# Two modulation groups share one PSUM bank, one copy, one set of transposes and one bias addition

## The chip, the cores and the metric

The kernel runs on one core of a Trainium2 chip. Its time is the device time of one execution in microseconds (us); the times compared here are medians of several executions.

## The reference

The reference is one step of a two-layer trunk with 128 prompt tokens and 128 sample tokens of width 2048, all in fp32. Each layer computes its own modulation: the silu of two condition vectors (`c_ctx` for the prompt, `c` for the samples) is multiplied with a 2048 x 12288 matrix and a bias is added. That gives six vectors of 2048 for each stream: shift, scale and gate of the mixer, and shift, scale and gate of the feed-forward.

```
mod = silu(c) @ w_mod[l] + b_mod[l]          # six vectors of 2048
h   = rms(x) * g * (1 + scale) + shift
x   = x + gate * mixer(h)                    # layer 0: attention, layer 1: mLSTM and latent attention
x   = x + gate2 * conv_ffn(modulated rms(x))
```

Of the 608 MB that the kernel moves, the two modulation matrices are 201 MB (384 loads of 512 KB).

## The kernel before, in words

**Slabs.** Weights come in slabs of 512 KB, 256 rows by 512 columns, through eight slots of the buffer `raw` (SyncE issues the loads). Two sorts pass through the same slots. An *own* slab belongs to a layer's projections: ScalarE rounds it to `w_hi` (`split_hi`, L461), VectorE makes the rest `w_lo` (`split_lo`, L468), and TensorE multiplies it with the tokens in 24 products of 256 columns (L597 to L599). A *mod* slab belongs to the modulation: TensorE streams the raw fp32 slab past 32 columns of `cond` (L558), of which only two, the two condition vectors, are not zero.

**Groups.** Eight mod slabs make a group of 512 modulation values. The sixteen chunks of 128 rows go in turn to four quads of 32 partitions of one PSUM bank (128 x 512), so that each quad holds a quarter of the sum in its first two rows. Behind the group ScalarE copies the bank to SBUF (`copy_mod_rows`, L566), TensorE transposes the four 128 x 128 blocks back into the same bank (`turn_mod`, L574), and VectorE adds the four quads and the bias (`add_mod_bias`, L583 and L585), which raises the semaphore `mod_done`. There are 48 groups, 24 for each layer.

**Stages.** The program is a list of `Phase` objects, in this order: a first stage of 8 groups alone (loop of four iterations of two groups), the even layer's input projection with 8 groups beside 72 own slabs, its two output projections (`out_b`, `out_a`) with 2 groups each, the feed-forward up-projection of layer 0 with 22 groups in 11 iterations (`up` 2, `up_end` 9), then, after the down-projection, `odd_qk` with 4 groups in 2 iterations and `odd_vo` with 2. In a stage with both sorts the slabs alternate four by four. An iteration of the up stage therefore has 32 positions: own slabs at 0 to 3, 8 to 11, 16 to 19 and 24 to 27, and mod batches at 4 to 7, 12 to 15, 20 to 23 and 28 to 31. The first group ends at position 15, the second at 31.

**Order on each engine.** Every engine runs its own list in program order. `placed` puts a piece so many positions behind the end of a group: the copy at the end itself, the transposes two positions later, behind that own slab's products, the addition three positions later. So the second group of an iteration ends at 31, is transposed behind own slab 1 of the next iteration, and is added on VectorE at its position 2. There VectorE has already done, of the next iteration, the split of own slabs 8 and 9 (splits run four own slabs ahead) and the product of the two halves of the feed-forward (L1067). The next mod batch is at position 4.

**Banks.** `mod_bank` alternates between banks 4 and 5, except where bank 5 is taken (`even_in`, `out_b`). In `mod_products` the first product of a group waits until enough additions are done:

```
if k == 0:
    wait(pe, mod_done.sem, f.mod_group(i, j) - (0 if f.one_bank or ... else 1))
```

With two banks the first product waits for the group before the last one, with one bank for the last one.

**Loads.** `sp_stream` fixes the order of the loads; own slabs are drawn ahead of mod slabs where possible. A slot is loaded again once its slab has been split (own) or multiplied (mod).

Of the kernel before, what the change touches and what calls it, by code (L numbers as in the profile page):

```python
# [54 lines left out]
LEAD_COLUMNS = 48  # L55
MOD_GROUPS = 6 * D // SLABW
# [106 lines left out]
class Tally:  # L163


    def __init__(self, sem):
        self.sem, self.base = sem, 0
# [14 lines left out]
class Phase:  # L182
# [5 lines left out]
    def __init__(self, load, iters, groups, per_group, mods=0, iter0=0, by_halves=True, one_bank=False, after_one_bank=False):  # L188
        self.load, self.iters, self.groups, self.per_group, self.mods, self.iter0 = \
            load, iters, groups, per_group, mods, iter0  # L190
        self.one_bank, self.after_one_bank = one_bank, after_one_bank
# [10 lines left out]
        self.mod_ends = [self.seq.index(("mod", j, MOD_SLABS - 1)) for j in range(mods)]  # L202
# [30 lines left out]
    def mod_bank(self, j):  # L233

        return MOD_BANK if self.one_bank else MOD_BANK + j % 2
# [43 lines left out]
def trunk(nc, ins, outs):  # L279
    ctx = ExitStack()  # L280
    with ctx:
# [15 lines left out]
        cond = sb("cond", [P, KD, QUAD])  # L297
        mod_rows = sb("mod_rows", [P, 2, SLABW])
        mod_sums = sb("mod_sums", [P, GROUP, 2])
# [81 lines left out]
        def ukv_load(sp, slot, i, g, k):  # L381
# [6 lines left out]
            "mod": Phase(None, 4, 0, 0, mods=2),  # L388
            "even_in": Phase(plain(ins["even_w_in"], 0, 9), 1, 9, KS, mods=8, one_bank=True),
            ("out_b", 0): Phase(half_rows(ins["even_w_out"], KS // 2), 1, 4, KS // 2, mods=2, one_bank=True),  # L390
            ("out_a", 0): Phase(half_rows(ins["even_w_out"], 0), 1, 4, KS // 2, mods=2, after_one_bank=True),
# [106 lines left out]
        def placed(f, pieces, mod_pieces):  # L498

            return [(end + d, piece, g)  # L500
                    for ends, all_ in ((f.ends, pieces), (f.mod_ends, mod_pieces))
                    for g, end in enumerate(ends) for d, piece in enumerate(all_) if piece is not None]
# [19 lines left out]
        def product_stream(pe, f, slab_products, left, beside=None, mod_steps=()):  # L522
            also = [lambda i, j, one=one: one(pe, f, i, j) for one in mod_steps] or [None]
            places = placed(f, [], [None, *also, lambda i, j: turn_mod(pe, f, i, j)])
# [37 lines left out]
        def copy_mod_rows(act, f, i, j):  # L562
            n = f.mod_group(i, j)
            act.wait_ge(mod_used.sem, f.mod_slab(i, MOD_SLABS * j + MOD_SLABS - 1) + 1)
            wait(act, rows_turned.sem, n - 1)
            act.activation(mod_rows[:, j % 2, :], banks[:, f.mod_bank(j), :], ACT.Copy).then_inc(rows_out.sem, 1)  # L566

        def turn_mod(pe, f, i, j):
            n = f.mod_group(i, j)
            if f.mod0 == 0 and isinstance(i, int) and i == 0 and j == 0:  # L570
# [6 lines left out]
        def add_mod_bias(dve, f, i, j):  # L577
            dve.wait_ge(rows_turned.sem, f.mod_group(i, j) + 1)
            l, tile = mod_columns(f, i, j)
            bias = par[:, PCOL["b_mod"] + l * 6 * KD:PCOL["b_mod"] + (l + 1) * 6 * KD]  # L580
            quads = banks[:, f.mod_bank(j), :].rearrange("p (t q s) -> p t s q", t=GROUP, q=QUADS)
            wait(dve, mod_done.sem, f.mod_group(i, j))
            dve.tensor_reduce(mod_sums[:], quads[:, :, 0:2], X_AXIS, ALU.add).then_inc(mod_summed.sem, 1)  # L583
            dve.wait_ge(mod_summed.sem, f.mod_group(i, j) + 1)
            dve.tensor_tensor(mod[:, l, tiles_at(tile, GROUP), :], mod_sums[:],  # L585
                              over(bias[:, tiles_at(tile, GROUP)], 2), ALU.add).then_inc(mod_done.sem, 1)
# [45 lines left out]
        with ExitStack() as scope:  # L632
# [5 lines left out]
            with nc.Block() as block:  # L638
# [6 lines left out]
                def _(act):  # L645
# [8 lines left out]
                    act.activation(cond[:, :, 0:2], par[:, PCOL["c_ctx"]:PCOL["c_ctx"] + 2 * KD]  # L654
# [148 lines left out]
        def project(phases, operands, act_pieces, dve_pieces, moving=(None, None, None, None), products=None,  # L803
# [44 lines left out]
            with nc.Block() as block:  # L848
# [12 lines left out]
                def _(act):  # L861
                    left, held = [], []
                    hold = phases[-1].next is not None and phases[-1].seq[-1][0] == "own"
                    for n, f in enumerate(phases):
                        if n == 0 and "act_first" in before:
                            before["act_first"](act)
                        if n == start:
                            for _, call in left:
# [3 lines left out]
                        left = split_stream(act, f, split_hi, placed(f, bound(act, f, act_pieces[n]),  # L872
                                                              bound(act, f, [copy_mod_rows, *mod_steps("act")])),
# [9 lines left out]
                def _(dve):  # L883
                    left, held = [], []
                    hold = phases[-1].next is not None and phases[-1].seq[-1][0] == "own"
                    for n, f in enumerate(phases):
                        if n == 0 and "dve_first" in before:
                            before["dve_first"](dve)
                        if n == start:
                            for _, call in left:  # L890
# [4 lines left out]
                                                              bound(dve, f, [None, *(mod_steps("dve") or [None]), None, add_mod_bias])),  # L895
# [254 lines left out]
        def even_layer(l):  # L1150
# [5 lines left out]
            with ExitStack() as scope:  # L1156
# [431 lines left out]
                def at_last_mod(one):  # L1588
                    return lambda eng, f, i, j: one(eng) if f is fm and isinstance(i, int) and i == fm.iters - 1 and j == 0 \
                        else None  # L1590

                squares_over()
                norm = norm_before(l, 0, xs, qkv[:, 0:KD], spread=fm.iters * fm.mods,
# [890 lines left out]
```

## Time and profile before

| what | value |
|---|---|
| median of three executions | 2729.6 us (2729.39, 2729.6, 2735.47) |
| span of the profiled execution (first to last instruction) | 2737.4 us |
| TensorE busy | 2603.3 us, 95% |
| VectorE busy, ScalarE busy | 1492.6 us, 1306.1 us |
| mean granted TensorE clock | 0.974 of full |
| DMA, bytes and mean rate | 608 MB, 222 GB/s |

The page of the profile gives no other time of the profiled execution than its span, which is 0.3% above the median. A timeline row has the start in us from the first instruction, the duration in us, the engine, the line of the kernel, the operation and its tiles, and how many instructions are merged in it; in square brackets stands the idle time just before it and what ended it. PE is TensorE's matmul, PEld its weight load, which runs beside it. DVE is VectorE, ACT ScalarE. The granted clock is 1.00 at 2.4 GHz and 0.50 at 1.2 GHz.

### The profile page before, as it was taken

To read this page: it belongs to the slowest core of one execution; us is meant where nothing else is said; L and a number is where in the kernel's file an instruction comes from. 1 tells how busy PE (TensorE), PEld (TensorE's weight loads), DVE (VectorE), ACT (ScalarE), POOL (GpSimd) and SP (SyncE) were. 2 spreads that over 40 slices of the span, in tenths; PEclk is the share of its full clock that TensorE was granted. 3 is DMA by queue.
4 is the path that set the end of the run, shared out by engine and by line. 5 is a ranking of instruction groups with operands and counts; after the bars stand their busy time and mean duration, and the time that the engine had idled before them with its cause. 6 is when DMAs were issued, how large, how long until landed. Compare 5 with 4: busy or idle time off the path is not lost. (4 is left out here: it accounts for less than half of the span.)

```text
span 2737.4 us, 52685 instructions
## 1 busy us (share of the span) xinstructions
PE 2603.3 (95%) x20922; PEld 2366.9 (86%) x20922; DVE 1492.6 (55%) x2018; ACT 1306.1 (48%) x1819; POOL 11.9 (0%) x20
## 2 busy tenths in 40 slices
PE   6899999989999999999999999789899999999998
PEld 1488988778888888899998889788899999999997
DVE  1335445554555455466775445544765655567776
ACT  1433444364444344456555444233565555556563
POOL 0000000000000000000000000000000000000000
PEclk9999999999999999999999999699999999999999
DMA  9886555668887788864645875132455555555553
GB/s 389 335 315 235 204 210 166 250 242 303 310 305 302 290 305 295 321 247 159 220 151 166 303 293 202 51 123 93 146 186 185 187 187 184 185 188 188 185 179 108
DMA packets 170070, 608.42 MB, mean 222 GB/s; under 512 B 18688, under 2 KB 25152, under 8 KB 169648
## 3 DMA queue, kind: packets, MB, share of 16 engines
q1 hardware_dynamic: 168624, 600.33, 61.8%
q10 hardware_dynamic: 512, 2.97, 0.3%
q8 instruction: 119, 1.95, 0.3%
q0 software_dynamic: 768, 2.79, 0.3%
q14 instruction: 47, 0.39, 0.0%
HBM read 601.38 MB, written 4.63 MB: 221 GB/s over the span
## 5 line engine op out<-in xcount | busy, mean ns | idle before, releaser
L468 DVE TENSOR_TENSOR w_lo<-raw,w_hi 128x1024 fp32r<-128x1024 f32 x756 | 924.7, 1225 | 1022.6 <-ACT w_hi L461 1017.1
L461 ACT ACTIVATE w_hi<-raw 128x1024 fp32r<-128x1024 f32 x756 | 798.7, 1058 | 1091.3 <-PE banks L599 850.3
L597 PE MATMUL banks<-xs_ffn,w_hi 128*128 128x256 f32 x4224 | 1189.6, 282 | 5.9 <-DVE xs_ffn L753 5.6
L599 PE MATMUL banks<-xs_ffn,w_lo 128*128 128x256 f32 x4224 | 1184.1, 280 | 0.0
L598 PE MATMUL banks<-xs_ffn,w_hi 128*128 128x256 f32 x4224 | 1178.1, 279 | 0.0
L597 PEld LDWEIGHTS banks<-xs_ffn,w_hi 128*128 128x128 f32 x4224 | 795.9, 188 | 43.8 <-issue 35.4
L598 PEld LDWEIGHTS banks<-xs_ffn,w_hi 128*128 128x128 f32 x4224 | 796.0, 188 | 0.0
L599 PEld LDWEIGHTS banks<-xs_ffn,w_lo 128*128 128x128 f32 x4224 | 795.2, 188 | 0.0
L558 PE MATMUL banks<-raw,cond 128*32 128x512 f32 x1536 | 242.4, 611 | 31.2 <-DMA raw<-in_w_mod 19.3
L597 PE MATMUL banks<-xs_even,w_hi 128*128 128x256 f32 x832 | 244.6, 294 | 13.8 <-DVE xs_even L1530 7.0
L598 PE MATMUL banks<-xs_even,w_hi 128*128 128x256 f32 x832 | 235.6, 283 | 0.0
L599 PE MATMUL banks<-xs_even,w_lo 128*128 128x256 f32 x832 | 235.3, 283 | 0.0
L597 PEld LDWEIGHTS banks<-xs_even,w_hi 128*128 128x128 f32 x832 | 160.2, 193 | 38.8 <-issue 28.4
L597 PE MATMUL banks<-xs_odd,w_hi 128*128 128x256 f32 (+2 forms) x640 | 182.6, 285 | 2.5 <-DVE xs_odd L753 2.4
L558 PEld LDWEIGHTS banks<-raw,cond 128*32 128x32 f32 x1536 | 44.8, 109 | 160.2 <-DMA raw<-in_w_mod 91.2
L599 PE MATMUL banks<-xs_odd,w_lo 128*128 128x256 f32 (+2 forms) x640 | 180.0, 281 | 0.0
L598 PE MATMUL banks<-xs_odd,w_hi 128*128 128x256 f32 (+2 forms) x640 | 179.9, 281 | 0.0
L598 PEld LDWEIGHTS banks<-xs_even,w_hi 128*128 128x128 f32 x832 | 160.2, 193 | 1.0 <-issue 1.0
L599 PEld LDWEIGHTS banks<-xs_even,w_lo 128*128 128x128 f32 x832 | 159.8, 192 | 0.0
L1031 DVE SCALAR_TENSOR_TENSOR y<-u,par,y 128x254 f32<-128x254 f32 x352 | 146.3, 478 | 20.8 <-ACT y L1018 18.2
L597 PEld LDWEIGHTS banks<-xs_odd,w_hi 128*128 128x128 f32 (+2 forms) x640 | 119.3, 186 | 13.4 <-issue 8.1
L1089 DVE TENSOR_TENSOR xs_ffn<-acts,xs_ffn 128x512 fp32r<-128x512 f32 x176 | 120.5, 685 | 0.0
(305 smaller groups left out, 2107.8 us busy)
## 6 DMA issues: line engine op xcount, KB each, us to landing
raw<-in_w_mod SPq DMA_DIRECT2D x384, 512.0 KB, 6.7
raw<-in_ffn_w_up SPq DMA_DIRECT2D x352, 512.0 KB, 3.6
raw<-in_ffn_w_down SPq DMA_DIRECT2D x176, 512.0 KB, 4.2
raw<-in_even_w_in SPq DMA_DIRECT2D x72, 512.0 KB, 4.2
raw<-in_odd_w_in SPq DMA_DIRECT2D x64, 512.0 KB, 6.7
raw<-in_even_w_out SPq DMA_DIRECT2D x32, 512.0 KB, 5.1
raw<-in_odd_w_out SPq DMA_DIRECT2D x32, 512.0 KB, 3.4
raw<-in_odd_w_tail SPq DMA_DIRECT2D x8, 448.0 KB, 4.0
```

What stands on the lines that cost most here:

```text
L461: act.activation(w_hi[:, o % SPLIT], raw[:, s % RAW], ACT.Copy).then_inc(hi_done.sem, 1)
L468: dve.tensor_tensor(w_lo[:, o % SPLIT], raw[:, s % RAW], w_hi[:, o % SPLIT].bitcast(F32), ALU.subtract).then_inc(lo_done.sem, 1)
L558: mm = pe.matmul(banks[quad:quad + QUAD, f.mod_bank(j), :], cond[:, n, :], raw[:, s % RAW, c, :], start=n < QUADS, stop=n >= KD - QUADS)
L597: pe.matmul(made, hi, x_hi, start=start and not second, stop=False, skip_group_check=second)
L598: pe.matmul(made, hi, x_lo, start=False, stop=False, skip_group_check=second)
L599: return pe.matmul(made, lo, x_hi, start=False, stop=stop, skip_group_check=second)
L1031: added = dve.scalar_tensor_tensor(yt, ut, weight(f, i, g, which, t), yt, ALU.mult, ALU.add)
L1089: dve.tensor_tensor(xs[:, slot_of(s), NT:2 * NT], acts[:, chunk0(s):chunk0(s) + CHUNKS], xs[:, slot_of(s), 0:NT].bitcast(F32), ALU.subtrac ...
```

## The change

Two consecutive groups become a pair, which lives in one bank. `cond` is widened from 32 to 34 columns with the condition vectors in columns 2 and 3. The first group of a pair takes columns 2 to 33, so that its sums land in rows 0 and 1 of every quad; the second takes columns 0 to 31, so its sums land in rows 2 and 3, and adds zeros to the rows of the first. Copy, transposes and bias addition run once for each pair, behind its second group; the addition sums four rows instead of two. The bank alternates in the first stage only; everywhere else each pair uses bank 4 and waits for the addition of the pair before. The first stage becomes one iteration of eight groups, written out. The three steps of the first inverse norm, which stood behind a group of its last iteration, are put at the same position of the stage.

```
-            "mod": Phase(None, 4, 0, 0, mods=2),
-            "even_in": Phase(plain(ins["even_w_in"], 0, 9), 1, 9, KS, mods=8, one_bank=True),
+            "mod": Phase(None, 1, 0, 0, mods=8, two_banks=True),
+            "even_in": Phase(plain(ins["even_w_in"], 0, 9), 1, 9, KS, mods=8),
...
-        self.mod_ends = [self.seq.index(("mod", j, MOD_SLABS - 1)) for j in range(mods)]
+        self.mod_ends = [self.seq.index(("mod", j, MOD_SLABS - 1)) for j in range(PAIR - 1, mods, PAIR)]
...
+    def pair(self, i, p):
+        return self.mod0 // PAIR + i * (self.mods // PAIR) + p
+
+    def mod_bank(self, p):
+        return MOD_BANK + (p % 2 if self.two_banks else 0)
...
         def mod_products(pe, f, i, s, j, k):
-            if k == 0:
-                wait(pe, mod_done.sem, f.mod_group(i, j) - (0 if f.one_bank or f.after_one_bank and j == 0 else 1))
+            p, second = j // PAIR, j % PAIR
+            if k == 0 and not second:
+                wait(pe, mod_done.sem, f.pair(i, p) - (1 if f.two_banks else 0))
+            columns = slice(2 - 2 * second, 2 - 2 * second + QUAD)
             for c in range(CHUNKS):
                 n = CHUNKS * k + c
                 quad = QUAD * (n % QUADS)
-                mm = pe.matmul(banks[quad:quad + QUAD, f.mod_bank(j), :], cond[:, n, :], raw[:, s % RAW, c, :],
-                               start=n < QUADS, stop=n >= KD - QUADS)
+                mm = pe.matmul(banks[quad:quad + QUAD, f.mod_bank(p), :], cond[:, n, columns], raw[:, s % RAW, c, :],
+                               start=n < QUADS and not second, stop=n >= KD - QUADS and bool(second))
...
-        def turn_mod(pe, f, i, j):
+        def turn_mod(pe, f, i, p):
+            n = f.pair(i, p)
...
             pe.wait_ge(rows_out.sem, n + 1)
             for t in range(GROUP):
-                mm = pe.transpose(banks[:, f.mod_bank(j), P * t:P * t + P], mod_rows[:, j % 2, P * t:P * t + P], ident)
+                mm = pe.transpose(banks[:, f.mod_bank(p), P * t:P * t + P], mod_rows[:, P * t:P * t + P], ident)
...
+            dve.tensor_reduce(mod_sums[:], quads[:, :, 0:2 * PAIR], X_AXIS, ALU.add).then_inc(mod_summed.sem, 1)
+            dve.wait_ge(mod_summed.sem, n + 1)
+            tiles = tiles_at(tile, GROUP * PAIR)
+            dve.tensor_tensor(columns[:, tiles, :].rearrange("p (v t) c -> p v t c", v=PAIR),
+                              mod_sums[:].rearrange("p t (v c) -> p v t c", v=PAIR),
+                              over(bias[:, tiles].rearrange("p (v t) -> p v t", v=PAIR), 2), ALU.add
+                              ).then_inc(mod_done.sem, 1)
```

## Rows read from the trace of the kernel before

**Rows 1.** The page's first part: each engine's busy time, share of the span, instructions.

```profile
PE 2603.3 (95%) x20922; PEld 2366.9 (86%) x20922; DVE 1492.6 (55%) x2018; ACT 1306.1 (48%) x1819; POOL 11.9 (0%) x20
```

**Rows 2.** Lines 574 and 583: duration in ns (least, median, most), first and last start.

```profile
L574 PE MATMUL banks<-const,mod_rows x192: 270/272/473, 30.7 to 1663.8; 128*128 128x128 f32 x192
...
L583 DVE TENSOR_REDUCE mod_sums<-banks x48: 180/184/193, 31.3 to 1666.0; 128x8 f32<-128x32 f32 x48
```

**Rows 3.** Busy time by stretch, first stage: PE, PEld, DVE, ACT, POOL, clock, DMA, GB/s.

```profile
40.00:60.00 20.00, 16.57 (x70) 3.00 (x68) 0.72 (x4) 1.03 (x2) 0.00 (x0) 1.00 1.03 409
```

**Rows 4.** Timeline of weight loads, up stage: where mod batches start.

```profile
611.59 0.16 PEld L558 LDWEIGHTS banks<-raw,cond 128*32 128x32 f32 x8
...
638.54 0.16 PEld L558 LDWEIGHTS banks<-raw,cond 128*32 128x32 f32 x8
...
667.78 0.16 PEld L558 LDWEIGHTS banks<-raw,cond 128*32 128x32 f32 x8
...
681.04 0.16 PEld L558 LDWEIGHTS banks<-raw,cond 128*32 128x32 f32 x8
...
694.74 0.16 PEld L558 LDWEIGHTS banks<-raw,cond 128*32 128x32 f32 x8
...
707.99 0.16 PEld L558 LDWEIGHTS banks<-raw,cond 128*32 128x32 f32 x8
...
709.87 0.14 PEld L558 LDWEIGHTS banks<-raw,cond 128*32 128x32 f32 x4 [0.88 <-DMA raw<-in_w_mod]
...
1141.20 0.16 PEld L558 LDWEIGHTS banks<-raw,cond 128*32 128x32 f32 x8
...
1170.78 0.16 PEld L558 LDWEIGHTS banks<-raw,cond 128*32 128x32 f32 x8
```

**Rows 5.** Timelines of ScalarE and VectorE, up stage: from a landing to the addition.

```profile
691.50 1.06 ACT L461 ACTIVATE w_hi<-raw 128x1024 fp32r<-128x1024 f32 x1 [4.62 <-DMA raw<-in_ffn_w_up]
...
692.60 1.23 DVE L468 TENSOR_TENSOR w_lo<-raw,w_hi 128x1024 fp32r<-128x1024 f32 x1 [2.80 <-ACT w_hi L461]
...
696.23 0.17 DVE L585 TENSOR_TENSOR mod<-mod_sums,par 128x8 f32<-128x8 f32 x1
...
641.68 0.17 DVE L585 TENSOR_TENSOR mod<-mod_sums,par 128x8 f32<-128x8 f32 x1
...
1143.84 0.17 DVE L585 TENSOR_TENSOR mod<-mod_sums,par 128x8 f32<-128x8 f32 x1
```

**Rows 6.** Timelines, even input stage: an addition and the next mod batch.

```profile
145.89 0.17 DVE L585 TENSOR_TENSOR mod<-mod_sums,par 128x8 f32<-128x8 f32 x1
...
149.31 0.16 PEld L558 LDWEIGHTS banks<-raw,cond 128*32 128x32 f32 x8
```

**Rows 7.** Timelines, odd stage: an addition and the mod batches around it.

```profile
1557.37 0.16 PEld L558 LDWEIGHTS banks<-raw,cond 128*32 128x32 f32 x8
...
1559.22 0.17 DVE L585 TENSOR_TENSOR mod<-mod_sums,par 128x8 f32<-128x8 f32 x1
...
1586.09 0.16 PEld L558 LDWEIGHTS banks<-raw,cond 128*32 128x32 f32 x8
```

**Rows 8.** TensorE's timeline: first matmuls after three spells of idleness.

```profile
421.71 0.36 PE L597 MATMUL banks<-xs_even,w_hi 128*128 128x256 f32 x1 [2.30 <-DVE xs_even L1530]
...
1829.60 0.55 PE L597 MATMUL banks<-xs_out1a,w_hi 128*128 128x256 f32 x1 [3.66 <-DVE vt L1932]
...
1853.58 0.38 PE L1999 MATMUL banks<-dg_odd,lat 128*128 128x128 f32 x1 [2.51 <-DVE dg_odd L1988]
```

**Rows 9.** Busy time by stretch, behind those spells, and over the up stage.

```profile
422.50:425.90 3.40, 3.40 (x18) 3.40 (x17) 0.00 (x0) 0.00 (x0) 0.00 (x0) 0.50 0.20 80
...
1828.80:1835.60 6.80, 6.00 (x27) 5.80 (x28) 3.55 (x5) 0.44 (x1) 0.00 (x0) 0.50 0.24 77
1853.60:1857.00 3.40, 3.40 (x29) 3.40 (x30) 1.83 (x3) 1.51 (x5) 0.00 (x0) 1.00 0.17 33
...
600.00:1190.00 590.00, 586.18 (x4823) 505.32 (x4823) 293.60 (x393) 265.23 (x333) 0.00 (x0) 1.00 0.80 300
```

More of the change, by code:

```diff
@@ L55 @@
 LEAD_COLUMNS = 48
+PAIR = 2
 MOD_GROUPS = 6 * D // SLABW
@@ L496, in split_stream, with placed @@
             return left_over(f, places)
-        def placed(f, pieces, mod_pieces):
+        def placed(f, pieces, mod_pieces, beside=()):
             return [(end + d, piece, g)
                     for ends, all_ in ((f.ends, pieces), (f.mod_ends, mod_pieces))
-                    for g, end in enumerate(ends) for d, piece in enumerate(all_) if piece is not None]
+                    for g, end in enumerate(ends) for d, piece in enumerate(all_) if piece is not None
+                    ] + [(f.slabs - MOD_SLABS, piece, 0) for piece in beside if f.mods and not f.groups]
         def run_pieces(f, places, i, s, first, left=()):
@@ L522, in product_stream @@
         def product_stream(pe, f, slab_products, left, beside=None, mod_steps=()):
-            also = [lambda i, j, one=one: one(pe, f, i, j) for one in mod_steps] or [None]
-            places = placed(f, [], [None, *also, lambda i, j: turn_mod(pe, f, i, j)])
+            places = placed(f, [], [None, None, lambda i, p: turn_mod(pe, f, i, p)],
+                            [lambda i, p, one=one: one(pe) for one in mod_steps])
             def body(i, first, last):
@@ L573, in turn_mod, with add_mod_bias @@
             for t in range(GROUP):
-                mm = pe.transpose(banks[:, f.mod_bank(j), P * t:P * t + P], mod_rows[:, j % 2, P * t:P * t + P], ident)
+                mm = pe.transpose(banks[:, f.mod_bank(p), P * t:P * t + P], mod_rows[:, P * t:P * t + P], ident)
             mm.then_inc(rows_turned.sem, 1)
-        def add_mod_bias(dve, f, i, j):
-            dve.wait_ge(rows_turned.sem, f.mod_group(i, j) + 1)
-            l, tile = mod_columns(f, i, j)
-            bias = par[:, PCOL["b_mod"] + l * 6 * KD:PCOL["b_mod"] + (l + 1) * 6 * KD]
[L581 to L586, printed above, removed]
+        def add_mod_bias(dve, f, i, p):
+            n = f.pair(i, p)
+            dve.wait_ge(rows_turned.sem, n + 1)
+            l = f.mod0 // MOD_GROUPS
+            tile = GROUP * (PAIR * n - l * MOD_GROUPS)
+            bias = par[:, PCOL["b_mod"] + l * 6 * KD:PCOL["b_mod"] + (l + 1) * 6 * KD]
+            columns = mod[:, l]
+            quads = banks[:, f.mod_bank(p), :].rearrange("p (t q s) -> p t s q", t=GROUP, q=QUADS)
+            wait(dve, mod_done.sem, n)
+            dve.tensor_reduce(mod_sums[:], quads[:, :, 0:2 * PAIR], X_AXIS, ALU.add).then_inc(mod_summed.sem, 1)
[5 more added lines that the diff above has]
+                              ).then_inc(mod_done.sem, 1)
         def tiles_at(n, k):
@@ L1586, in first_folds @@
                             fold_half(dve, first_sq, q, n, back=8)
-                def at_last_mod(one):
-                    return lambda eng, f, i, j: one(eng) if f is fm and isinstance(i, int) and i == fm.iters - 1 and j == 0 \
-                        else None
                 squares_over()
-                norm = norm_before(l, 0, xs, qkv[:, 0:KD], spread=fm.iters * fm.mods,
+                norm = norm_before(l, 0, xs, qkv[:, 0:KD], spread=fm.mods // PAIR,
                                    between=(lambda act, b: split_hi(act, fe, 0, b), lambda dve, b: split_lo(dve, fe, 0, b)))
```

41 lines of the change are left out of this document (20 added, 21 removed).

## Prediction

> **What bounds the kernel now.** I began with the page's first part: TensorE is busy 95% of the span and no other engine more than 55% [rows 1]. So a microsecond taken from TensorE's list is worth one, unless TensorE waits at that place anyway. Then I looked for such places stage by stage. In the first stage the DMA moves 409 GB/s with all its engines busy, and TensorE takes each slab as it lands [rows 3]: there nothing on an engine counts. In the up stage, where 11 of the 24 pairs lie, TensorE never rests long, and the granted clock is 1.00 throughout [rows 9]. I put its mod batches side by side [rows 4]. From the batch at 667.78 to that at 681.04 are 13.26 us, with no transposes between; from there to 694.74 are 13.70, with one set; to 707.99 again 13.25. Four batches and two sets make 53.92 us for an iteration without a stall. But ten iterations, from the batch at position 20 (611.59) to the same one at 1170.78, take 559.19 us: 20.0 more. Each iteration thus stalls 2.0 us on average. The timeline puts them at the batch at positions 12 to 15, on landings of `w_mod`, as at 709.87 [rows 4]. Last I followed VectorE through one iteration [rows 5]: own slab 8 lands only at 691.50, its split on VectorE begins at 692.60, and the bias addition, which stands behind two splits and the 1.2 us product in VectorE's list, runs at 696.23.
>
> **What is removed.** 24 of 48 copies, sets of transposes and additions. The 272 ns of one transpose [rows 2] are mostly overlap; what a set costs TensorE is the difference of the batch distances, 13.70 - 13.26 = 0.44 us [rows 4], and it contains the set's waits. Four of the 24 sets lie in the DMA-paced first stage and are worth nothing there [rows 3]. Twenty remain: 4 beside the even input, 2 beside its outputs, 11 in the up stage, 3 in the odd stages. 20 x 0.44 = 8.8 us less. In the up stage the set that goes is the first group's, which stands behind the stall at 12 to 15 and before the batch at 20, so the stall doesn't swallow it. The copies on ScalarE and the additions on VectorE lie beside TensorE's products and give nothing by themselves.
>
> The Trainium skill ("TensorE: Matmul & The Clock Gate", Part 4: PE-mode transpose) gives some 275 ns for one 128 x 128 transpose in a kernel. Four of them would be 1.1 us and twenty sets 22 us, an estimate from that page. The durations agree with it, the batch distances don't: in a stream of products the four overlap. The sum goes by the distances.
>
> **What is added: a wait.** In the up stage the banks alternated, so the first product of a group needed only the addition before the last one. Now all pairs use bank 4, and the batch at position 4 needs the addition of the pair that ended at 31. That is the one at 696.23 + 0.17 = 696.40, while TensorE comes to the batch at 694.74: 1.66 us late [rows 4, 5]. The ten such places of the up stage, the first with 641.85 against 638.54 and the last with 1144.01 against 1141.20 [rows 4, 5], are late by 3.31, 1.66, 3.34, 2.64, 3.06, 3.06, 1.86, 2.72, 2.80 and 2.81 us, 27.3 in all; with 0.1 for the signal and the longer reduction, 28.3. Behind the waiting product stand TensorE's own slabs 8 to 11 and through them everything. VectorE can't be sooner: it waits for ScalarE's split, that for slab 8's landing, and this load is issued behind four mod loads that wait for the batch at 28.
>
> The lateness takes the place of the stall at 12 to 15. The loads of that batch are released by the splits of slabs 8 to 11, which wait for landings and not for the new stall, so they land when they did, and TensorE, coming later, finds them there. At each of the ten places the new wait is longer than the old stall; net 28.3 - 20.0 = 8.3 us more. In the odd stage one place waits 2.0 + 0.1 us (1559.39 against 1557.37) and had stalled 28.72 - 26.96 = 1.8 in that iteration [rows 7]: 0.3. A second one costs between nothing and 0.8; I take 0.4. Together 9.0 us.
>
> Elsewhere the wait costs nothing. The even stages had one bank before, and there the addition ends 3.2 us ahead of the next batch (146.06 against 149.31) [rows 6]. The Trainium skill ("PSUM — Partial Sum Buffer", Summary: rules for kernel authors) advises a different bank for what is read while matmuls run, which speaks against this change. By this rule alone every stage with one bank would be at risk; the trace says that only the stages are where the addition comes late.
>
> **What the wait does to the clock.** The new stall is one idle spell of 1.6 to 3.3 us, where the old one was spread over single slabs, each with products between. The trace has eight spells between 1.8 and 2.7 us with the clock full before. Six were followed by a granted clock of 0.50, that is 1.2 instead of 2.4 GHz, for about 3.4 us, as behind the 2.30 us at 421.71; two were not, as behind the 2.51 us at 1853.58 [rows 8, 9]. The three spells between 3.1 and 3.7 us all were, one with 6.8 us of half clock [rows 8, 9]. With eleven new spells (ten and one) I expect eight drops. A stretch of 3.4 us at half clock does 1.7 us of work and costs 1.7; part of it can fall into the spell itself, so I take 1.4 each: 11.2 us. The bounds are none (0) and eleven times 3.4 us (37).
>
> **The rest.** The reduction sums four rows instead of two; it took 184 ns [rows 2], and on the two chains where it stands alone before a norm it can cost at most that once more: 0 to 0.4 us, counted 0.1. Unequal column offsets in `cond`, no `start` in the second group, and a first stage written out instead of looped are not in the trace. The weight loads of the mod products leave 0.3 us of 0.43 idle, the DMA covers the first stage; I bound them by 1 us to both sides and count nothing.
>
> **Sum.** -8.8 + 9.0 + 11.2 + 0.1 = +11.5 us on the profiled execution's 2737.4, which is 2748.9; nothing else of this execution is known than its span, 0.3% above the median. The same difference on the median: 2729.6 + 11.5 = 2741.1 us.
>
> **The rivals.**
>
> *The wait comes, the clock holds.* Two of eight spells did no harm, and in the first stage the gaps between landings leave it at 1.00 [rows 3]. Then -8.8 + 9.0 + 0.1: 2730 us.
>
> *The other side: the addition is done in time.* Then only the removed transposes count: 2729.6 - 8.8 = 2720.8. It decides at the landing of own slab 8: this would have to come 1.7 to 3.3 us sooner after the batch at 28 than now, or VectorE would have to do the addition before the splits. For it speaks that its input, the transposed bank, is ready behind TensorE's own slab 1; against it VectorE's order, which the change leaves as it is [rows 5].
>
> *The clock stays low longer.* If each of the eleven spells costs 6.8 us of half clock, as one in the trace did [rows 9], 37 instead of 11: 2767 us.
>
> *A set of transposes is worth 1.1 us.* If TensorE really gave the four one after another, by their durations [rows 2], 20 x 1.1 = 22 would go instead of 8.8, and the rest of the forecast stands: 2728 us. The batch distances speak against it. This is what the skill's page would make of it.
>
> **How the numbers follow.** Forecast 55%, at 2741 with a range of its own of 2732 to 2753 (five to eleven drops at 1 to 1.7 us, waits up to 3 us off); clock holds 22%; addition in time 12%; clock low longer 6%; costlier transposes 5%. A measurement can tell about 0.3% from no change, here 8.2 us. Slower than 2737.8: most of the forecast (0.44) and the long drops, with a little of the second: 0.51. Faster than 2721.4: half of the third and small parts of others: 0.11. Between: 0.38. The range leaves out the long drops and half of the case on the other side: 2721 to 2754.
>
> **What would show it.** In the profile after, L574 should have 96 matmuls, and the batches from 20 to 28 should still be 13.26 us apart, those from 16 on without a set between. At position 4 of the up stage TensorE's weight load should show an idle time of 1.6 to 3.4 us that the bias addition on VectorE ended, and the waits on `w_mod` at 12 to 15 should be all but gone. Behind those spells the row of the granted clock should fall below 1.00 in the up stage. If the idle time at position 4 is missing, the term of the wait is wrong; if it is there with the clock at 1.00, the term of the clock; if the stall at 12 to 15 stays beside it, the exchange of the two is wrong and the result is slower still.

## The result, and the profile after

The changed kernel takes 2710.7 us (median of 2703.22, 2710.12, 2711.28 and 2714.22) against 2729.57: a ratio of 0.9924, 95% interval 0.9902 to 0.9945. The forecast was 2741.0 with a range from 2721 to 2754, so it is wrong in sign and misses by 30 us. The profiled execution is the one of 2703.22 us (span 2701.4, mean granted clock 0.970). Executions over 1.5% above the fastest of the same kernel are left out below: one of e3's (2740.91 us) and two of e18's (2742.73 and 2750.16).

I looked first whether the forecast's steps took place. They did. These are the page's first part after (answering to [rows 1]), and of the view by line the transposes and the reduction ([rows 2]):

```profile
PE 2538.4 (94%) x20826; PEld 2308.7 (85%) x20826; DVE 1483.9 (55%) x1970; ACT 1292.2 (48%) x1795; POOL 11.7 (0%) x20
...
L583 PE MATMUL banks<-const,mod_rows x96: 270/272/421, 40.6 to 1657.3; 128*128 128x128 f32 x96
...
L595 DVE TENSOR_REDUCE mod_sums<-banks x24: 214/218/225, 41.3 to 1659.4; 128x16 f32<-128x64 f32 x24
```

96 transposes instead of 192, 24 reductions instead of 48, each 34 ns longer. Next the waits of the mod products' weight loads over the up stage, in the kernel before and then after. The first line gives duration and number; below it stands what ended the idle time before them, with us and times:

```profile
L558 PEld LDWEIGHTS banks<-raw,cond x656: 106/109/110, 611.6 to 1171.7; 128*32 128x32 f32 x164
its engine sat idle before it (us, times) until:
  DMA raw<-in_w_mod: 24.1, 25
  issue: 19.2, 64
```

```profile
L567 PEld LDWEIGHTS banks<-raw,cond x656: 105/110/178, 607.7 to 1173.0; 128*32 128x32 f32 x164
its engine sat idle before it (us, times) until:
  issue: 54.2, 92
```

The stalls on `w_mod` at positions 12 to 15 are gone, all of them. In their place stands the wait at position 4. TensorE's own rows show it with its releaser. Here are two of the ten places from the timeline after, and the sum from the view by line (the last part is the idle time before the line and what ended it):

```profile
691.10 1.92 PE L567 MATMUL banks<-raw,cond 128*32 128x512 f32 x16 [1.88 <-DVE mod L598]
...
1086.83 0.64 PE L567 MATMUL banks<-raw,cond 128*32 128x512 f32 x4 [2.79 <-DVE mod L598]
...
L567 PE MATMUL banks<-raw,cond 128*32 128x512 f32 x1536 | 235.3, 632 | 59.9 <-DVE mod L598 30.9 <-DMA raw<-in_w_mod 17.4 <-PEq L653 11.4
```

30.9 us behind the bias addition: ten spells of 1.88 to 3.49 us in the up stage, 27.0 in all (forecast 28.3), and 2.53 and 1.42 us in the odd projection. Behind six of the ten and behind the first of the odd ones the clock fell. Busy time by stretch (PE, PEld, DVE, ACT, POOL, then clock, DMA share, GB/s), behind one spell and over the up stage ([rows 9]):

```profile
746.20:749.60 3.40, 3.40 (x16) 0.61 (x15) 2.15 (x2) 0.00 (x0) 0.00 (x0) 0.50 0.78 210
...
600.00:1190.00 590.00, 563.03 (x4740) 491.65 (x4740) 285.76 (x363) 255.98 (x317) 0.00 (x0) 0.98 0.81 297
```

The clock fell to 1.2 GHz seven times where I expected eight. What a drop costs is read from the distance from one mod batch's weight loads to the next: 14.64 us behind a drop, 12.96 us without one:

```profile
746.08 0.19 PEld L567 LDWEIGHTS banks<-raw,cond 128*32 128x32 f32 x8 [2.46 <-issue]
...
760.72 0.16 PEld L567 LDWEIGHTS banks<-raw,cond 128*32 128x32 f32 x8
```

```profile
662.78 0.16 PEld L567 LDWEIGHTS banks<-raw,cond 128*32 128x32 f32 x8
...
675.74 0.16 PEld L567 LDWEIGHTS banks<-raw,cond 128*32 128x32 f32 x8
```

So each drop costs some 1.6 us. Everything in the sum was there, and yet the kernel is faster.

The time came from stages that the change doesn't touch. The number of TensorE's instructions in 100 us, of the layer-0 down stage and of the layer-1 feed-forward, tells it; first before, then after:

```profile
1300.00:1400.00 100.00, 100.00 (x859) 1.00 0.62 209
2100.00:2200.00 100.00, 100.00 (x851) 1.00 0.56 184
```

```profile
1300.00:1400.00 100.00, 100.00 (x885) 1.00 0.64 215
2100.00:2200.00 100.00, 100.00 (x885) 1.00 0.58 193
```

(These rows count two or three instructions that began ahead of the stretch; below I give the counts without them: 857 and 849 before, 883, or 882, in both stages after.) TensorE is busy all the time in both, at full clock, on the same instructions; only the products' spacing differs: 100 us by the count gives 116.7 and 117.8 ns before, 113.3 ns after. The layer-1 feed-forward is 27 us shorter by it and the down stage 7.

What had the change to do with them? It changes sizes: `cond` goes from 2048 to 2176 bytes a partition, `mod_rows` from 4096 to 2048, `mod_sums` from 32 to 64. What is allocated behind them, and that is every buffer of the stages, lies 1888 bytes lower. The moving operand `xs` of the feed-forward begins at byte 161344 instead of 163232; the split weights `w_hi` and `w_lo`, allocated ahead of the three, stay at 49280 and 65664.

### The profile page after: what moved, and what is told of

Its sections match the earlier page's. It is cut to its first block and busy times, and to the rows that moved or that the text cites. A ratio compares the mean times of both kernels' runs of the same rounds, so it can differ in the third digit from the quotient of the medians.

```text
span 2701.4 us, 52181 instructions
## 1 busy us (share of the span) xinstructions
PE 2538.4 (94%) x20826; PEld 2308.7 (85%) x20826; DVE 1483.9 (55%) x1970; ACT 1292.2 (48%) x1795; POOL 11.7 (0%) x20
## 5 line engine op out<-in xcount | busy, mean ns | idle before, releaser
L614 PE MATMUL banks<-xs_ffn,w_lo 128*128 128x256 f32 x4224 | 1171.4, 277 | 0.0
L567 PE MATMUL banks<-raw,cond 128*32 128x512 f32 x1536 | 235.3, 632 | 59.9 <-DVE mod L598 30.9
```

Of the source, the lines that this page charges most:

```text
L567: mm = pe.matmul(banks[quad:quad + QUAD, f.mod_bank(p), :], cond[:, n, columns], raw[:, s % RAW, c, :], start=n < QUADS and not second, st ...
L614: return pe.matmul(made, lo, x_hi, start=False, stop=stop, skip_group_check=second)
```

## The experiments

### The address apart from the pairing: e1, e2 and e3

e1 is the changed kernel with an unused tensor that puts the later buffers back:

```
         mod_sums = sb("mod_sums", [P, GROUP, 2 * PAIR])
+        pad = sb("pad", [P, 472])
         lam = sb("lam", [P, 1])
```

> The changed kernel with an unused tensor of 1888 bytes a partition behind mod_sums, so that every tensor allocated after it (lam, sums, the stages' xs, qkv, acts) lies where the kernel before has it; not an instruction differs. Address theory (the products' spacing of 113.3 ns after against 116.7 to 117.8 ns before comes from where the moving operands lie in SBUF): the spacing goes back to 116.7 to 117.8 ns in both feed-forward stages and the time rises by 19 to 38 us, to 2730 to 2748 us, slower than the kernel before by up to 0.7%. Phase theory (the stream locks into a spacing by how it starts) and code theory (by where the instructions lie): the spacing stays near 113 ns and the time within 2703 to 2714 us. Run-to-run theory (each execution draws its spacing): the times scatter over 2703 to 2735 us with no bond to the kernel.

e2 is the kernel before, moved to the changed kernel's addresses. It has one buffer for the copied rows instead of two, so each copy also waits for the transposes of the group before:

```
-        mod_rows = sb("mod_rows", [P, 2, SLABW])
+        mod_rows = sb("mod_rows", [P, 1, SLABW])
         mod_sums = sb("mod_sums", [P, GROUP, 2])
+        pad = sb("pad", [P, 40])
         lam = sb("lam", [P, 1])
...
-            wait(act, rows_turned.sem, n - 1)
-            act.activation(mod_rows[:, j % 2, :], banks[:, f.mod_bank(j), :], ACT.Copy).then_inc(rows_out.sem, 1)
+            wait(act, rows_turned.sem, n)
+            act.activation(mod_rows[:, 0, :], banks[:, f.mod_bank(j), :], ACT.Copy).then_inc(rows_out.sem, 1)
```

> The kernel before with mod_rows cut to one buffer (2048 bytes less a partition) and an unused tensor of 160 bytes behind mod_sums, so that every later tensor lies where the changed kernel has it; the modulation works as before, each copy of rows now also waits for the transposes of the group before, over 10 us earlier. Address theory: the products go to 113.3 ns in the stages from 1200 us on and the time falls by 19 to 38 us, to 2692 to 2711 us, with nothing paired. Phase and code theory: spacing 116.7 to 117.8 ns, time 2729 to 2736 us. Run-to-run theory: anything in 2703 to 2735 us, and not bound to the kernel.

e3 is the changed kernel as it is.

> The changed kernel unaltered, for the scatter of its time and of its products' spacing from one load to the next. Address and code theory: 2703 to 2714 us, 113.3 ns in both feed-forward stages again, as in the first profile. Phase theory: the spacing may come out at another value in some stage, and the time anywhere in 2703 to 2735 us. Run-to-run theory: the same, and the kernel before, run beside it, scatters likewise.

The kernel before, run beside them 28 times, took 2725.27 to 2738.94 us, median 2730.46. e1: 2747.78 us (2746.23 to 2756.69), 1.0078 of it (1.0059 to 1.0097), at and above the upper end of what I had given for the address theory. e2: 2715.88 us, 0.9915 (0.9887 to 0.9944), but in two groups, five executions at 2691.82 to 2696.36 and six at 2715.88 to 2720.56. e3 likewise: five at 2700.13 to 2710.26, six at 2730.5 to 2735.2. The two stretches in e1, e2 and e3:

```profile
1300.00:1400.00 100.00, 100.00 (x860) 1.00 0.56 190
2100.00:2200.00 100.00, 100.00 (x859) 1.00 0.57 189
```

```profile
1300.00:1400.00 100.00, 100.00 (x885) 1.00 0.58 185
2100.00:2200.00 100.00, 100.00 (x852) 1.00 0.57 187
```

```profile
1300.00:1400.00 100.00, 100.00 (x885) 1.00 0.65 214
2100.00:2200.00 100.00, 100.00 (x851) 1.00 0.57 184
```

The address theory holds in direction: at the old place neither kernel's profile shows 883, at the new one both do, with or without pairing. But it isn't all. At the new place a stage runs at 883 or at 849, and the same program can come out either way: the layer-1 stage of e3 stood at 849, that of the first profile at 883. The four timed executions of the changed kernel that gave 2710.7 us all lay in the faster group; of e3's eleven, five. The phase theory thus has its part, inside the address theory. The group of an execution that wasn't profiled I read from its time alone, by the empty stretch of some 16 to 20 us between the two. In every profile at these addresses the time's group goes with layer 1's rate; the down stage draws its rate too and shifts the time within a group (e18's profile, of an execution at 2708.51 us, has 849 in the down stage and 883 in layer 1).

### Which addresses are good: e5, e6, e7

The changed kernel with 32, 64 and 448 unused bytes behind `mod_sums`:

```
+        pad = sb("pad", [P, 8])    # e5; 16 in e6, 112 in e7
         lam = sb("lam", [P, 1])
```

> The changed kernel with an unused tensor of 32 bytes a partition behind mod_sums; not an instruction differs. The moving operand of the feed-forward products begins at byte 161376 instead of 161344, an odd multiple of 32 as in the kernel before (163232). Alignment theory (what counts is whether the moving operand begins at a multiple of 64 bytes): the products space at 116.7 to 117.8 ns in every execution, never 113.3, and the time is that of the changed kernel at the old addresses, 2746 to 2757 us. Distance theory (the size of the shift counts, through where the buffers lie against each other): 32 bytes hardly matter, and the time is 2700 to 2705 us in some executions and 2730 to 2735 us in others, as for the changed kernel.

> The same with 64 bytes: the moving operand begins at byte 161408, a multiple of 64 and not of 128 less or more than the changed kernel's, which was 64 above a multiple of 512. Alignment theory: as the changed kernel, 2700 to 2705 us in some executions and 2730 to 2735 us in others. Distance theory: the same, so this run only checks that a shift by itself costs nothing; a time of 2746 us or more in all executions speaks against the 64-byte rule.

> The same with 448 bytes: the moving operand begins at byte 161792, a multiple of 2048. Alignment theory with 64 bytes as the unit: two groups of executions, 2700 to 2705 and 2730 to 2735 us. If a larger unit counts: all executions in the lower group, at 113.3 ns in both feed-forward stages (2700 to 2705 us). Distance theory: no bond to the multiple, either group.

Both my theories failed here. Measured: 2768.13, 2790.09 and 2776.12 us, 1.0147, 1.0216 and 1.017 of the kernel before, each with an interval within 0.002 and all executions in one group. Sixty-four bytes that nothing uses cost the changed kernel 58 us against the median of its upper group in e3 (2731.9), 87 against that of the lower (2703.6). The two stretches of e6:

```profile
1300.00:1400.00 100.00, 100.00 (x835) 1.00 0.56 185
2100.00:2200.00 100.00, 100.00 (x835) 1.00 0.57 184
```

833 products in both, 120.0 ns each; e5 had 845 and 845, e7 842 and 842. So multiples of 64 aren't the rule, and small shifts matter more than the change did.

### What must lie where: e9, e10, e11, e12, e13

One pad ahead of `xs` or behind it, by layer:

```
+                # e9: 64 bytes in layer 0; e10: in layer 1; e12: 512 and 320 bytes
+                pad_ahead = sb(f"pad_ahead{l}", [P, (16, 0)[l]], scope=scope) if (16, 0)[l] else None
                 xs = sb(f"xs_ffn{l}", [P, KD, 2 * NT], F32R, scope)
+                # e9: 64 bytes in layer 1; e10: in layer 0
+                pad_behind = sb(f"pad_behind{l}", [P, (0, 16)[l]], scope=scope) if (0, 16)[l] else None
```

> The changed kernel with 64 unused bytes a partition ahead of the moving operand of the layer-0 feed-forward (xs, and the buffers behind it, 64 bytes on; acts stays) and 64 bytes behind that of layer 1 (only the buffers behind xs move). With 64 bytes ahead of everything both stages spaced their products at 120.0 ns (833 in 100 us) instead of 113.3 (883) or 117.8 (849). Theory that the address of the moving operand alone counts: the layer-0 down stage goes to 833 products in 100 us, layer 1 stays at 883 or 849. Rival, that the buffers of the other engines count (tb, sq, u, y through VectorE's and ScalarE's traffic): both stages go to 833. Rival, that acts or the small buffers count: both stay at 883 or 849.

> The mirror image: 64 bytes behind the moving operand in layer 0, ahead of it in layer 1. Moving-operand theory: layer 0 at 883 or 849 products in 100 us, layer 1 at 833, which alone adds about 14 us (757.7 us of stage at 117.8 ns become 772 us at 120.0 ns). The rivals: both at 833, or neither.

e9, then e10:

```profile
1300.00:1400.00 100.00, 100.00 (x836) 1.00 0.53 180
2100.00:2200.00 100.00, 100.00 (x885) 1.00 0.58 194
```

```profile
1300.00:1400.00 100.00, 100.00 (x852) 1.00 0.60 200
2100.00:2200.00 100.00, 100.00 (x836) 1.00 0.54 183
```

The stage whose `xs` moved goes to 833, the other keeps 883 or 849, both ways round. It is the place of the moving operand; the buffers of VectorE and ScalarE behind it can move without effect. (2728.38 and 2756.86 us, one execution each.)

Then the place against what? e11 puts 64 bytes ahead of the first tensor, so that all distances stay:

```
+        pad = sb("pad", [P, 16])
         raw = sb("raw", [P, RAW, CHUNKS, SLABW])
```

> The changed kernel with 64 unused bytes a partition ahead of its first tensor, so that weights, moving operands and all else lie 64 bytes on and keep their distances. Theory that the distance between the moving operand and the split weights counts: as the changed kernel, 2700 to 2741 us, 883 or 849 products in 100 us. Theory that the moving operand's own address counts: as with 64 bytes behind mod_sums, 2781 to 2793 us, 833 in 100 us.

e13 puts them between the raw slabs and the split weights:

```
+        pad = sb("pad", [P, 16])
         w_hi = sb("w_hi", [P, SPLIT, CHUNKS, SLABW], F32R)
```

> The changed kernel with 64 unused bytes a partition between the raw slabs and the split weights: the split weights, the moving operands and all else lie 64 bytes on, the raw slabs stay. Theory that the distance from the moving operand to the split weights counts (both are read by TensorE in the same products): 883 or 849 products in 100 us in both feed-forward stages. Rival, the distance to the raw slabs, which the transfers write and ScalarE and VectorE read: 833 in both.

e11 took 2713.18 us (2704.51 to 2741.73), where e6 took 2781 and more; e13, once, 2709.76. The second stretch of e11, then of e13:

```profile
2100.00:2200.00 100.00, 100.00 (x885) 1.00 0.57 192
```

```profile
2100.00:2200.00 100.00, 100.00 (x884) 1.00 0.58 193
```

With the same `xs` at byte 161408 that gave 833 in e6, both have 882. So what counts is the distance from the moving operand to something that moves along in both, that is to a tensor from `w_hi` to `mod_sums`; the distance to the raw slabs is out, since e13 changed it. Of those tensors the products read the split weights alone, and I take it to be the distance to them. That last step is argued: no run moves the split weights by themselves, and none tells TensorE's reading of them from ScalarE's and VectorE's writing.

> The changed kernel with 512 bytes ahead of the moving operand in layer 0 and 320 bytes in layer 1. If the pattern repeats each 512 bytes, the layer-0 down stage stays at 883 or 849 products in 100 us; if not, it goes to some other rate from 833 to 857. Layer 1 then lies 256 bytes from the weights' multiple of 512, the farthest that the offsets tried leave out (of those, 416 of 512 gave 857, 0 gave 842, 96 gave 845, 128, that of the weights, gave 833): if distance from the weights' offset is what helps, at least 857.

e12 (2741.66 us): 883 products in the down stage, 512 bytes on, and 833 in layer 1, 320 bytes on. The repetition at 512 holds. My other idea, that a place far from the weights' offset would be good, was wrong: 256 bytes away is as bad as none.

### The offsets that were left: e14 and e15

> The changed kernel with its bias addition first in VectorE's order in the up stage, and 128 bytes ahead of the moving operand in layer 0, 160 in layer 1: the distance to the split weights is then 64 and 96 bytes above a multiple of 256. Measured so far, as products in 100 us by distance above a multiple of 256: 0 gave 833 (three stages), 32 gave 857 (and 849 once), 128 gave 842, 192 gave 883 or 849, 224 gave 845. Theory that the rate goes by the distance above a multiple of 256 alone: any value from 833 to 883, the same for 64 in layer 0 here as for 64 in layer 1 of the next run. Rival, that it goes by something else that these runs changed too: the two differ by more than the 883 and 849 of one kernel.

> The same with 224 bytes ahead in layer 0 and 128 in layer 1: 160 and 64 bytes above a multiple of 256. Theory of the distance above a multiple of 256: layer 1 gives the count of layer 0 in the run before; 160, 32 short of the 192 of the changed kernel, gives some value from 842 to 883.

Both are the kernel of e8, below, with pads ahead of `xs` as in e9. They took 2732.19 and 2693.42 us, once each. With them all eight offsets in steps of 32 are measured. The table has the distance from `w_hi` to `xs`, as it lies above a multiple of 256, and the products in 100 us of every stage profiled at it (from the same two stretches):

| bytes above a multiple of 256 | products in 100 us | kernels |
|---|---|---|
| 0 | 833, 833, 833, 833, 833 | e6 (both stages), e9, e10, e12 |
| 32 | 857, 849, 857, 857 | before, e1 |
| 64 | 849, 883 | e14, e15 |
| 96 | 833 | e14 |
| 128 | 842, 842 | e7 |
| 160 | 843 | e15 |
| 192 | 883 or 849 | after, e2, e3, e4, e8, e9, e10, e11, e12, e13, e16, e17, e18 |
| 224 | 845, 845 | e5 |

The changed kernel's 192 is one of the two best, by chance, and no offset gave 883 every time. That the pattern goes by 256 rests on one pair, e6's distance at a multiple of 512 and e12's at 256 above one; every other offset was measured on one side only. Why these offsets and not others, no run here shows.

### The wait, taken away: e4, e8, e16

VectorE's addition moved ahead in its own list, everywhere (e4), in the up stage to right behind position 0 (e8), and there and in the odd projection (e16):

```
-                                                              bound(dve, f, [None, None, None, add_mod_bias]),
+                                                              bound(dve, f, [None, None, add_mod_bias]),    # e4
...
+                                                              bound(dve, f, [None] * (1 if f in (ph["up", 0], ph["up_end", 0]) else 3) + [add_mod_bias]),    # e8; e16 names odd_qk and odd_vo too
```

> The changed kernel with the bias addition one place earlier in VectorE's order (behind position 2 instead of 3 after the pair's end), ahead of one more 1.23 us split that waits for a weight transfer. Theory that the wait at position 4 of the up stage is the addition queued behind the splits: the 30.9 us of TensorE idle behind the bias addition shrink to under 10, the clock falls behind fewer than 3 of the 12 spells, and the time falls by 15 to 28 us against the changed kernel. Rival, that another wait (the transfers or the copy of rows) takes its place: the spells stay above 1 us each and the time within 5 us of the changed kernel's.

(Its record's name and that of e8 speak of two places; it is one.) e4 took 2708.61 us (2684.62 to 2722.47). The edit was too weak: 20.5 of the 30.9 us stayed. Its timeline of VectorE shows why, ahead of a batch that began at 807.3:

```profile
804.20 1.23 DVE L473 TENSOR_TENSOR w_lo<-raw,w_hi 128x1024 fp32r<-128x1024 f32 x1 [1.80 <-ACT w_hi L466]
805.34 1.22 DVE L1083 TENSOR_TENSOR acts<-y 128x1024 f32 x1
806.48 0.21 DVE L595 TENSOR_REDUCE mod_sums<-banks 128x16 f32<-128x64 f32 x1
807.00 0.17 DVE L598 TENSOR_TENSOR mod<-mod_sums,par 128x16 f32 x1 [0.31 <-DVE mod_sums L595]
```

The split of slab 8, which waits for its transfer, and the gating product still stood ahead. e8 passes them too.

> The changed kernel with the bias addition of the up stage placed right behind position 0 in VectorE's order, ahead of the split of slab 8 (which waits for a weight transfer) and of the gating product of 1.22 us; in the profile of the run with the addition two places earlier, these two stood between the end of the transposes (800.2 us) and the addition (806.5 us). Theory that the queue on VectorE is the wait: under 4 us of TensorE's idle time behind the bias addition stay in the up stage, no drop of the clock there but at its start, and the time is 2680 to 2690 us where the layer-1 feed-forward products space at 113.3 ns and 2705 to 2715 us where they space at 117.8 ns. Rival, that the weight transfers then end the wait: spells of 1 to 3 us stay at position 4, released by transfers, and the time is that of the run before, 2685 to 2722 us.

2686.3 us (2679.11 to 2710.42), 0.9853 of the kernel before (0.9819 to 0.9886). The same place in e8's timeline, and its line of the mod products:

```profile
796.19 0.21 DVE L595 TENSOR_REDUCE mod_sums<-banks 128x16 f32<-128x64 f32 x1
796.72 0.18 DVE L598 TENSOR_TENSOR mod<-mod_sums,par 128x16 f32 x1 [0.31 <-DVE mod_sums L595]
797.74 1.22 DVE L473 TENSOR_TENSOR w_lo<-raw,w_hi 128x1024 fp32r<-128x1024 f32 x1 [0.85 <-ACT w_hi L466]
798.88 1.22 DVE L1083 TENSOR_TENSOR acts<-y 128x1024 f32 x1
...
L567 PE MATMUL banks<-raw,cond 128*32 128x512 f32 x1536 | 234.4, 611 | 34.6 <-DMA raw<-in_w_mod 18.9 <-PEq L653 11.7 <-DVE mod L598 3.9
```

The addition runs before the split; 3.9 us behind it are left, all in the odd projection, and the clock is 1.00 over the up stage:

```profile
600.00:1190.00 590.00, 588.95 (x4965) 517.14 (x4965) 308.14 (x397) 272.06 (x339) 0.00 (x0) 1.00 0.83 310
```

The theory of VectorE's queue holds, the transfers' rival doesn't.

### The pairing's own price: e16, e17, e18

> The changed kernel with the bias addition right behind position 0 in VectorE's order in the up stage and in the odd projection too. In the run with the up stage alone, two spells of 2.60 and 1.30 us were left in the odd projection and 3.9 us of idle time behind the addition. Theory of the queue on VectorE: these go as well, and the executions stand at 2675 to 2687 us (layer 1 at 883 products in 100 us) or 2699 to 2707 us (849), 21 to 25 us below the changed kernel in the same group, and 12 to 17 us below the kernel before at the same addresses. Rival, that the odd projection waits for its transfers instead: no change against the run with the up stage alone, 2679 to 2710 us.

> The kernel before with its buffers at the changed kernel's addresses, as in the second run: 2692 to 2697 us or 2716 to 2721 us. It says what the changed kernel and the repaired one are to be compared with.

> The changed kernel once more, beside the two at its addresses: 2700 to 2710 us or 2730 to 2735 us. If the forecast's sum (+11.5 us for the change itself) holds, its two groups lie 8 to 15 us above those of the kernel before at the same addresses; if the pairing is a gain as it stands, below them.

Three kernels at equal addresses on one chip. e16: 2679.81 and 2688.85, and four at 2704.21 to 2718.01 (the profiled one, with 849 in both stages). e17: five at 2688.95 to 2697.0, one at 2718.8. e18: six at 2699.02 to 2710.99, four at 2734.14 to 2738.8. The medians of the groups, with the earlier runs at these addresses:

| kernel, at the new addresses | lower group | upper group |
|---|---|---|
| before (e2, e17) | 2692.9 (10) | 2718.8 (7) |
| changed (first runs, e3, e18) | 2704.8 (15) | 2734.4 (10) |
| changed, addition first (e8, e16) | 2681.5 (6) | 2706.7 (6) |

The change by itself costs 11.9 and 15.6 us; with the addition in time it gains 11.4 and 12.1. The medians mix chips and the down stage's two rates. Profiles with equal rates in both stages say the same without them: from e2 to e3 (882 or 883, then 849) the span grows from 2716.3 to 2729.0 us, 12.7 more, and from e2 to e8 it falls to 2701.1, 15.2 less. In e16 no idle time behind the addition is left, but its times don't tell it from e8: what the odd projection had to give, some 4 us, is less than six executions in two groups resolve. The medians of e16, e17 and e18 (2705.18, 2692.63, 2722.56 us) mostly say which group the draws fell in; the groups are what compares.

## Why the prediction was wrong

Two profiles at equal addresses and equal rates (882 or 883 products in both stages) lay the sum open: e17 (span 2690.5) and the first profile of the changed kernel (2701.4). The first matmuls that spread each inverse norm mark the stages; e17, then after:

```profile
92.58 0.71 PE L698 MATMUL banks<-const,rt 128*128 128x128 f32 x4 [0.69 <-DVE rt L711]
566.37 1.22 PE L698 MATMUL banks<-const,rt 128*128 128x128 f32 x4 [0.69 <-DVE rt L711]
1425.18 1.22 PE L698 MATMUL banks<-const,rt 128*128 128x128 f32 x4 [0.69 <-DVE rt L711]
1949.03 1.22 PE L698 MATMUL banks<-const,rt 128*128 128x128 f32 x4 [0.68 <-DVE rt L711]
2679.84 1.22 PE L698 MATMUL banks<-const,rt 128*128 128x128 f32 x4 [0.69 <-DVE rt L711]
```

```profile
92.78 0.71 PE L712 MATMUL banks<-const,rt 128*128 128x128 f32 x4 [0.69 <-DVE rt L725]
562.99 1.22 PE L712 MATMUL banks<-const,rt 128*128 128x128 f32 x4 [0.69 <-DVE rt L725]
1434.64 1.22 PE L712 MATMUL banks<-const,rt 128*128 128x128 f32 x4 [0.69 <-DVE rt L725]
1959.97 1.22 PE L712 MATMUL banks<-const,rt 128*128 128x128 f32 x4 [0.69 <-DVE rt L725]
2690.77 1.22 PE L712 MATMUL banks<-const,rt 128*128 128x128 f32 x4 [0.69 <-DVE rt L725]
```

| stage | e17 | after | difference | forecast for it |
|---|---|---|---|---|
| even | 473.8 | 470.2 | -3.6 | -2.6 (six sets) |
| up and down, layer 0 | 858.8 | 871.7 | +12.9 | +13.7 (-4.8 +8.3 +10.2) |
| odd | 523.9 | 525.3 | +1.5 | +0.4 (-1.3 +0.7 +1.0) |
| feed-forward, layer 1 | 730.8 | 730.8 | 0.0 | 0 |
| whole span | 2690.5 | 2701.4 | +10.9 | +11.5 |

(The 10.2 and 1.0 are the forecast's 11.2 for the clock, shared out over ten and one spells.) Other pairs agree for the layer-0 feed-forward: 861.1 us in e2 and 874.9 in e3, 13.8 more, and at the old addresses 872.9 in the kernel before and 886.2 in e1, 13.3 more. So, by the forecast's steps:

- *A set of transposes, 0.44 us.* Right. The batch distance with one and without, where the products run at 113.3 ns in both, is 13.42 us (e17, below) and 12.96 us (after, shown above), 0.46 apart. The rival of 1.1 us a set falls.

```profile
678.46 0.16 PEld L559 LDWEIGHTS banks<-raw,cond 128*32 128x32 f32 x8
...
691.88 0.16 PEld L559 LDWEIGHTS banks<-raw,cond 128*32 128x32 f32 x8
```

- *The wait at position 4, and that it takes the place of the stalls at 12 to 15.* Right in place, size and exchange: 27.0 us of 28.3, with 24.1 us of stalls gone (20.9 in e17).
- *The clock.* Right: seven drops of eight, some 1.6 us each instead of 1.4, 11 us in all.
- *The rest, where I counted nothing and bounded the unknown by 1 us to both sides.* This is the step that failed: a term of -12 to -38 us was put at nothing. I listed the changed column offsets and the written-out loop, and passed over what else the smaller buffers do: they move the stages' buffers, and the fp32 products, three quarters of TensorE's time (17,856 of them by 116.7 ns are 2084 us), read one of them. What this gave or took, from e17 and e2 against the kernel before, is -12 to -38 us (2718.8 and 2692.9 against 2730.5), up to three times the sum that I worked out. No row of the profile before could have priced it, but two rows in it were a sign: 857 and 849 in two stages with the same instructions at full clock, a difference of 0.9% without any wait. I had read only the up stage for its rates. A sign of my own list failed with the step: the batches from 20 to 28 should still have been 13.26 us apart, and they are 12.96 apart.
- *The rival of the addition in time* asked for 8.8 us less; e8 and e16 show 11.4 to 12.1 against the kernel before at the same place (15.2 between the profiles of e2 and e8). A term that it left out: with the pair, the stalls on `w_mod` in the up stage are 10.1 us in e8 and 15.1 in e16, where e17 has 20.9 and e2 23.1. I read it so that VectorE and ScalarE have less to do between the splits, but no run separates that, and 6 to 13 us fewer stalls are as much as the surplus or more; the sum of this rival stays open.

The measured 2710.7 us lie 18.9 under the kernel before: 12 more for the change itself, as forecast, and some 31 less for the addresses, in four executions that all drew the faster group. That draw is luck: by the medians above, the other group would have given 2734.4 us, inside my range. At the old addresses the same change makes the kernel slower by 0.78% (e1, 2747.78 us), inside my range too.

The Trainium skill ("SBUF — State Buffer", section "A bandwidth-pool intuition that's wrong (but worth ruling out)") gives TensorE a second, independent read port for the weight loads. By that alone the distance between moving operand and weights would be of no account; e9 to e13 show that here the place of the moving operand against the weights, and whatever moves along with them, makes the difference between 113 and 120 ns a product, and the measurement decides.

## What to carry to other kernels

A change that alters the size of a persistent buffer moves everything allocated behind it. Before its time is put down to what it does, pad it back to the old addresses and move the kernel before to the new ones: the two runs tell what the change does from where it puts things. And where a tensor is waited for, look whether its producer is merely late in its engine's list: one line in VectorE's order was worth 23 to 28 us here.

## What the runs showed of the hardware

- Products of split fp32 weights (128 x 128, loaded for each) with a 256-column moving operand stream at 113.3, 116.7, 117.8, 118.3, 118.8 or 120.0 ns each at the full clock, 833 to 883 in 100 us, 6%. The rate goes by where the moving operand lies in SBUF against the tensors ahead of it (e9 to e13), of which the products read the split weights.
- At the better offsets (192 and, once each, 64) there are two rates, 113.3 and 117.8 ns. A stage without a break keeps the one it started with to its end (the 100 us from 2000, 2100, 2300 and 2500 us hold 884 or 885 instructions after, 851 in e3), and the next execution may draw the other. In the up stage, where mod batches break the stream, it changes from batch to batch: after, the distances without a set are 12.96 or 13.36 us, with the spacing at 113.3 or 117.8 ns inside.
- A spell of 2.29 us was followed by a clock of 0.50, one of 3.20 us too (913.03 to 916.23), but those of 2.87 (860.28) and 2.93 us (973.51) weren't: the length of one spell alone didn't decide it.
